# Queries, scores and choice of layer 1 by halves of four heads, and idle products ahead of TensorE's waits

**Trace summary.** One profiled execution on the slowest core, in us unless ns is written; L12 is line 12 of the kernel. 1 busy time (PEld: TensorE's weight loads), 2 busy tenths in 40 slices (PEclk: granted clock), 3 DMA queues, 4 the chain that ended last, 5 costly groups with the idle time before them and its releaser, 6 DMA issues.

```text
span 885.1 us, 7698 instructions; the slowest of 8 cores (859.6 to 885.1 us)
## 1 busy us (share of the span) xinstructions
PE 590.0 (67%) x2634; PEld 315.2 (36%) x2634; DVE 503.0 (57%) x1324; ACT 98.7 (11%) x215; POOL 373.4 (42%) x415
## 2 busy tenths in 40 slices
PE   4999998649999877786666756765326467213234
PEld 3997965625555434332222322221003133100000
DVE  1799434839653675647674577644745321664344
ACT  1331221020100010000100001000100121110000
POOL 3000000425566555656564665565654100266550
PEclk9999997757788899989897999787558567755555
DMA  8997346768899999999999999999998998199994
GB/s 224 348 336 248 123 144 191 192 237 279 299 324 328 328 331 327 316 323 333 325 320 326 299 337 319 332 325 332 319 329 326 321 337 320 51 320 331 318 341 163
DMA packets 64614, 257.17 MB, mean 291 GB/s; under 512 B 7312, under 2 KB 7456, under 8 KB 58560
## 3 DMA queue, kind: packets, MB, share of 16 engines
q0 software_dynamic: 55648, 202.02, 69.2%
q1 hardware_dynamic: 8928, 54.66, 18.5%
HBM read 256.52 MB, written 0.13 MB: 290 GB/s over the span
## 4 chain that ended last, share of the span: by engine, by line
DMA 33%; PE 30%; DVE 12%; POOL 11%; issue 9%; another core or an unknown queue 3%; ACT 2%; SPq 1%; POOLq 0%; DVEq 0%
DMA u_rows<-u_dram,expert 19%; DMA v_rows<-v_dram,expert 12%; PE ps L716 11%; POOL u_rows L373 6%; POOL v_rows L373 5%; PE ps L418 3%; PE ps L431 3%; PE ps L665 2%; DMA raw<-stream_dram 2%; DVE tmp L1064 2%; DVE u_rows L1319 2%; PE ps L483 1%; PE ps L720 1%; PE ps L612 1%
## 5 line engine op out<-in xcount | busy, mean ns | idle before, releaser
L1319 DVE SCALAR_TENSOR_TENSOR u_rows<-u_rows,ps 128x1024 f32<-128x1024 f32 x192 | 232.7, 1220 | 227.8 <-DMA u_rows<-u_dram,expert 166.6
L716 PE MATMUL ps<-v_rows,weight 128*128 128x512 f32 x512 | 283.9, 710 | 98.8 <-DVE weight L1332 50.1
L373 POOL DMA_INDIRECT u_rows<-u_dram,expert x192 | 182.4, 950 | 226.2 <-DVE expert L1296 152.5
L373 POOL DMA_INDIRECT v_rows<-v_dram,expert x192 | 181.5, 945 | 190.1 <-PE ps L716 91.0
L716 PEld LDWEIGHTS ps<-v_rows,weight 128*128 128x128 f32 x512 | 111.1, 226 | 264.5 <-issue 176.5
L720 PE MATMUL ps<-v_rows,weight 128*32 128x256 f32 x512 | 63.5, 602 | 135.5 <-DVE weight L1332 80.2
L720 PEld LDWEIGHTS ps<-v_rows,weight 128*32 128x32 f32 x512 | 14.1, 137 | 184.2 <-DMA v_rows<-v_dram,expert 108.9
L939 ACT ACTIVATE gelu<-dot 128x2 f32<-128x2 f32 x96 | 19.3, 203 | 476.3 <-DVE u_rows L1319 343.9
L418 PE MATMUL ps<-xT_t,raw 128*128 128x160 f32 (+1 forms) x288 | 42.9, 309 | 0.0
L418 PEld LDWEIGHTS ps<-xT_t,raw 128*128 128x128 f32 x288 | 41.1, 190 | 1.2 <-issue 0.2
L1332 DVE TENSOR_SCALAR weight<-ident,gelu,gate 128x128 f32<-128x128 f32 x128 | 39.7, 361 | 1.8 <-ACT gelu L939 1.8
(11 more groups left out here) (283 smaller groups left out, 581.8 us busy)
## 6 DMA issues: line engine op xcount, KB each, us to landing
raw<-stream_dram SPq DMA_DIRECT2D x45, 1024.0 KB, 16.9
u_rows<-u_dram,expert POOLq DMA_INDIRECT x192
v_rows<-v_dram,expert POOLq DMA_INDIRECT x192
ln_par<-ln_dram SPq DMA_DIRECT2D x4, 512.0 KB, 11.7
keys_t<-keys_dram SPq DMA_DIRECT2D x2, 1024.0 KB, 16.2
xT_t<-xT_dram SPq DMA_DIRECT2D x4, 256.0 KB, 8.3
raw<-stream_dram SPq DMA_DIRECT2D x2, 512.0 KB, 10.5
ln_par_b<-ln_b_dram SPq DMA_DIRECT2D x4, 256.0 KB, 13.6
```

The costliest lines, as they stand in the source:

```text
L373: pool.indirect_dma_start(to[:, n % ROWS, :], None, table, bass.IndirectOffsetOnAxis(ap=B.expert[:, u, k:k + 1], axis=0)).then_inc(arrived ...
L716: last = pe.matmul(acc[:, f], B.weight[:, n % ROWS, :], row[:, f], start=first, stop=end, skip_group_check=True)
L1319: dve.scalar_tensor_tensor(r, r, 1.0, h, ALU.mult, ALU.mult, accum_out=B.dot[:, u, k:k + 1]).then_inc(dots, 1)
```

**Starting point.**

| what | before |
|---|---|
| measured, median of 3 runs | 889.97 us (884.56 to 894.86) |
| the profiled execution's own time | 886.79 us |
| its span on the slowest core (core 7) | 885.1 us |
| spans of the 8 cores | 859.6 to 885.1 us |
| mean granted TensorE clock of the cores | 0.773 to 0.821 |
| busy share PE, DVE, POOL, ACT (core 7) | 67%, 57%, 42%, 11% |
| chain that ended last, by engine | DMA 33%, PE 30%, DVE 12%, POOL 11%, issue 9% |

**Computes.**

```python
h = x
for l in range(DEPTH):                      # DEPTH = 2; SEQ = 256, D_MODEL = 1024
    if l < N_A_LAYERS:                      # layer 0
        mix = _hgrn2(h, hg_w_in[l], lb_all[l], hg_norm_w[l], hg_w_o[l])
    else:                                   # layer 1: 16 query heads, 4 key/value heads, window 128
        mix = _swa_sink(h, k_sh, v_sh, sw_w_q[jb], sw_sinks[jb], sw_w_o[jb], cos, sin)
    h = _layernorm(DN_ALPHA * h + mix, ln_mix_g[l], ln_mix_b[l])
    h = _layernorm(DN_ALPHA * h + _peer(h, peer_w_q[l], peer_sub_keys[l], peer_u[l], peer_v[l]),
                   ln_ffn_g[l], ln_ffn_b[l])
    if l == N_A_LAYERS - 1:
        k_sh, v_sh = _shared_kv(h, w_kv, cos, sin)

def _peer(h, w_pq, sub_keys, u_tab, v_tab): # 8 heads, 2 x 128 sub-keys, 16384 experts, top 16
    q = (xf @ w_pq).reshape(T, PEER_HEADS, 2, PEER_HALF)
    s = jnp.einsum('thcd,hckd->thck', q, sub_keys)
    s1, i1 = lax.top_k(s[:, :, 0], K)
    s2, i2 = lax.top_k(s[:, :, 1], K)
    cand = (s1[..., :, None] + s2[..., None, :]).reshape(T, PEER_HEADS, K * K)
    cidx = (i1[..., :, None] * NK + i2[..., None, :]).reshape(T, PEER_HEADS, K * K)
    top_s, j = lax.top_k(cand, K)
    idx = jnp.take_along_axis(cidx, j, axis=-1)
    gate = jax.nn.softmax(top_s, axis=-1)
...
    a = jnp.einsum('td,thkd->thk', xb, u_tab[ib])
    w = gb * jax.nn.gelu(a, approximate=False)
    return jnp.einsum('thk,thkd->td', w, v_tab[ib])
```

**Patch.** In layer 1 the queries are no longer formed in one block of 512 columns. Their eight weight units are loaded in another form: unit n of the first four holds the first 256 columns of each part for two of the eight blocks of the sum, the other four hold the second 256. Queries, copy, transposes, copy, scores and copy go once for the first half (four heads) and once for the second, in other banks; the spread of h stands between them. VectorE's choice of the first heads waits for the first half alone (`sc_copied` 5), that of the second heads for 6. The load of layer 1's keys moves ahead of the loads of these weights. And a helper `keep_busy(n, bank)` puts n products of the identity with itself (128x128, into a bank that nothing reads) ahead of eleven waits of TensorE: two groups in layer 0 ahead of its queries (10 and 2), nine between the layers (5, 8, 1, 4, 16, 3, 5, 8, 1).

```diff
--- before.py
+++ after.py
@@ -76,6 +76,7 @@
 
 SLOTS = 32
 GROUP = 2
+Q1_BANKS, Q1_TURN, Q1_SCORES = (5, 4), (6, 3), (7, 6)
 NG = SLOTS // GROUP
 UNITS = 6
 A_UNITS = 4
@@ -319,13 +320,16 @@
                 load(u)
             sp.wait_ge(row_ready, 4)
             load_ln_b(2)
-            for u in range(U_PQ1, U_PQ1 + 4):
-                load(u)
-
             sp.wait_ge(sc_ready, 4)
             sp.dma_start(B.keys_t[:], keys[1]).then_inc(keys_in, 16)
-            for u in range(U_PQ1 + 4, N_UNITS):
-                load(u)
+
+            for n in range(8):
+                half, i = divmod(n, 4)
+                u = U_PQ1 + n
+                sp.wait_ge(unit_done, u - RING + 1)
+                sp.dma_start(ring[:, u % RING, :].rearrange("p (j c) -> p j c", j=2),
+                             stream[U_PQ1 + 2 * i:U_PQ1 + 2 * i + 2, :, half * D:(half + 1) * D].rearrange(
+                                 "j p c -> p j c")).then_inc(w_in[u % RING], 16)
             sp.wait_ge(row_ready, 5)
             load_ln_b(3)
             sp.wait_ge(row_ready, 6)
@@ -437,6 +441,12 @@
 
             def two(bank, n):
                 return lambda c: ps[:, bank, c * 256:c * 256 + n]
+
+            def keep_busy(n, bank):
+
+
+                for _ in range(n):
+                    pe.matmul(ps[:, bank, 0:P], ident[:], ident[:], start=True, stop=True)
 
 
 
@@ -653,8 +663,10 @@
 
             pe.wait_ge(folds, 1)
             pe.wait_ge(keys_in, 16)
+            keep_busy(10, 5)
             turn_a(2, 1)
             whole_b(1, 1)
+            keep_busy(2, 5)
             pe.wait_ge(hT_ready, 1)
 
             def first_queries(k, cols, done):
@@ -756,8 +768,11 @@
             last.then_inc(a_turned, 1)
 
 
+            keep_busy(5, 3)
             whole_b(2, 4)
+            keep_busy(8, 3)
             turn_b(6, 4)
+            keep_busy(1, 3)
             pe.wait_ge(hT_ready, 4)
 
             kv_w = [unit(U_KV + i) for i in range(2)]
@@ -772,6 +787,7 @@
                 quarter_unit(U_WQ + k, k, 2, lambda dc: B.hT[:, dc, P:])
             pe.wait_ge(kvb_copied, 1)
             pe.matmul(ps[0:OWN, 5, :], fold[:], C.kv_sum[:], start=True, stop=True).then_inc(kvb_done, 1)
+            keep_busy(4, 3)
             pe.wait_ge(roped, 2)
             for g in range(GRP):
                 last = pe.transpose(ps[0:HD, 6, g * P:(g + 1) * P], C.q_row[:, g * HD:(g + 1) * HD], ident[:])
@@ -788,11 +804,13 @@
                                  C.q4T[0:HD, kv].rearrange("p g t -> p (g t)"),
                                  B.kT2[0:HD, kv, :], start=True, stop=True)
             last.then_inc(logits, 1)
+            keep_busy(16, 3)
             pe.wait_ge(probs, 1)
             for kv in range(KVH):
                 pe.transpose(ps[:, 6, kv * P:(kv + 1) * P], B.prob[:, kv, 0:P], ident[:])
                 last = pe.transpose(ps[0:OWN, 7, kv * P:(kv + 1) * P], B.prob[:, kv, P:], ident[:])
             last.then_inc(p_turned, 1)
+            keep_busy(3, 3)
             pe.wait_ge(p_read, 2)
             for kv in range(KVH):
                 v = slice(KV + kv * HD, KV + (kv + 1) * HD)
@@ -810,28 +828,38 @@
                 quarter_unit(U_O1 + k, k, 2, lambda dc: aoT[:, dc, :])
 
 
+            keep_busy(5, 3)
             whole_b(3, 2)
+            keep_busy(8, 3)
             turn_b(4, 5)
+            keep_busy(1, 3)
             pe.wait_ge(hT_ready, 5)
-            for dc in range(DC):
-                w = unit(U_PQ1 + dc)
-                for q in range(PARTS):
-                    last = pe.matmul(ps[q * OWN:(q + 1) * OWN, 5, :], B.hT[:, dc, P:], w[:, q * 512:(q + 1) * 512],
-                                     start=(dc == 0), stop=(dc == DC - 1), skip_group_check=True)
-                last.then_inc(unit_done, 1)
-            pe.wait_ge(q1_copied, 1)
-            for c in range(4):
-                last = pe.transpose(ps[:, 6, c * P:(c + 1) * P], C.q1_row[:, c * P:(c + 1) * P], ident[:])
-            last.then_inc(q1_turned, 1)
-            pe.wait_ge(q_copied, 9)
             pe.wait_ge(keys_in, 32)
-            for j in range(4):
-                for n in range(4):
-                    c = 4 * n + j
-                    last = pe.matmul(ps[n * OWN:(n + 1) * OWN, 7, j * NKEYS:(j + 1) * NKEYS], q1_t[:, c, :],
-                                     B.keys_t[:, c, :], start=True, stop=True)
-            last.then_inc(sc_ready, 1)
-            spread_b(hps_1)
+
+            for half in range(2):
+                for i in range(4):
+                    w = unit(U_PQ1 + 4 * half + i)
+                    for j in range(2):
+                        dc = 2 * i + j
+                        for q in range(PARTS):
+                            last = pe.matmul(ps[q * OWN:(q + 1) * OWN, Q1_BANKS[half], 0:QUART], B.hT[:, dc, P:],
+                                             w[:, j * D + q * QUART:j * D + (q + 1) * QUART], start=(dc == 0),
+                                             stop=(dc == DC - 1), skip_group_check=True)
+                    last.then_inc(unit_done, 1)
+                pe.wait_ge(q1_copied, half + 1)
+                for c in range(2):
+                    last = pe.transpose(ps[:, Q1_TURN[half], c * P:(c + 1) * P],
+                                        C.q1_row[:, half * QUART + c * P:half * QUART + (c + 1) * P], ident[:])
+                last.then_inc(q1_turned, 1)
+                pe.wait_ge(q_copied, 9 + half)
+                for j in range(2):
+                    for n in range(4):
+                        last = pe.matmul(ps[n * OWN:(n + 1) * OWN, Q1_SCORES[half], j * NKEYS:(j + 1) * NKEYS],
+                                         q1_t[:, 4 * n + 2 * half + j, :], B.keys_t[:, 8 * half + 2 * n + j, :],
+                                         start=True, stop=True)
+                last.then_inc(sc_ready, 1)
+                if half == 0:
+                    spread_b(hps_1)
             for k in range(SLOTS):
                 add_row(5, k, acc_1)
             whole_b(4, 2)
@@ -1009,13 +1037,17 @@
 
 
             copy_turned_b(5, 4)
-            act.wait_ge(unit_done, N_UNITS)
-            act.activation(C.q1_row[:], ps[:, 5, :], ACT.Copy).then_inc(q1_copied, 1)
-            act.wait_ge(q1_turned, 1)
-            act.activation(q1_t[:].rearrange("p (j c) t -> p c j t", c=4),
-                           ps[:, 6, :].rearrange("p (c j t) -> p c j t", c=4, j=PARTS),
-                           ACT.Copy).then_inc(q_copied, 1)
-            copy_scores(5, 7, 0)
+            for half in range(2):
+                f = slice(half * QUART, (half + 1) * QUART)
+                act.wait_ge(unit_done, U_PQ1 + 4 * half + 4)
+                act.activation(C.q1_row[:, f], ps[:, Q1_BANKS[half], 0:QUART], ACT.Copy).then_inc(q1_copied, 1)
+                act.wait_ge(q1_turned, half + 1)
+                act.activation(q1_t[:].rearrange("p (j c) t -> p c j t", c=4)[:, 2 * half:2 * half + 2],
+                               ps[:, Q1_TURN[half], 0:2 * P].rearrange("p (c j t) -> p c j t", c=2, j=PARTS),
+                               ACT.Copy).then_inc(q_copied, 1)
+                act.wait_ge(sc_ready, 5 + half)
+                act.activation(B.sc[:, 0, 2 * half:2 * half + 2].rearrange("p c k -> p (c k)"),
+                               ps[:, Q1_SCORES[half], 0:2 * NKEYS], ACT.Copy).then_inc(sc_copied, 1)
             exp_gates(5)
             for g in range(5 * NG, 6 * NG):
                 gelu(g)
@@ -1251,7 +1283,7 @@
                 if u == 0:
                     dve.wait_ge(sc1st_copied, h1)
                 else:
-                    dve.wait_ge(sc_copied, u)
+                    dve.wait_ge(sc_copied, u + (h0 if u == 5 else 0))
                 c = slice(2 * h0, 2 * h1)
                 top16(B.val, B.ix_u, B.sc[:, u % 5], B.cut, range(2 * h0, 2 * h1))
                 if u < A_UNITS:
```

**Forecast.** The prediction took full DMA engines (share 0.97, 321 GB/s) to bound the kernel from layer 1's first gather on. Its terms, 6 + 4 + 1 - 1.5 = 9.5 us, took 890 to 880.5 us, range 873.5 to 887.5.

**Effect.** The edit saved 1.1% of the run time.

| | before | changed |
|---|---|---|
| measured on one chip, median of 18 runs each | 890.6 us | 880.39 us (877.79 to 887.07) |
| ratio, 95% interval | | 0.989 (0.9871 to 0.991) |
| spans of the 8 cores in the profiled execution | 859.6 to 885.1 us | 865.2 to 877.5 us |
| granted TensorE clock, mean of each core | 0.773 to 0.821 | 0.810 to 0.832 |

The changed kernel is 10.2 us faster by the medians, 8 to 11.5 us by the interval.

What follows compares the result with a forecast made beforehand.

Steps and rivals of the forecast that it cites:

- 6 + 4 + 1 - 1.5: Gains in us from split queries, idle products between the layers and in layer 0, less overrun waits: 9.5 us.
- The halves: 6 us at the full clock, or 4.5 us at the lower one: Layer 1's queries: the first heads' choice needs only the first half, ready after 6.3 us instead of 12.5.
- The idle products between the layers: 4 us: Stage before layer 1's queries, mostly at 1.2 GHz: holding TensorE at 2.4 GHz gives back perhaps 4 us.
- these small products: Small products of 730 to 735 us: held at 2.4 GHz they give back up to 3 us.
- Three things that were counted on: At 2.4 GHz: output projection (L612) gives back 1.3 us, attention's queries 1.5, logits and transposes 1.
- Idle products that overrun their waits: 1.5 us lost: 16 idle products before a 5.46 us wait take 6.8 us at the half clock, 1.4 us too long.
- The strongest way to slower: Clock stays low, idle products overrun every wait, added instructions are fetched late: split's 4.5 us eaten, end at 893 us.
- Layer 0: 1 us: Idle products in layer 0 may give 1 us by the same rise of TensorE's clock.
- The load of keys finds idle time.: Layer 1's key load, moved ahead of the weights, finds idle time; no size given.
- is ready some 8 us later: Layer 1's second half of queries: ready inside the first choice's 9.7 us, so it costs nothing.
- its weights have landed by then: Layer 1's second-half query weights are in place in time, so the second half costs nothing.
- A gather that starts earlier moves the end by about as much.: From layer 1's first gather on, DMA engines are full (share 0.97, 321 GB/s), so earlier gathers move the end about equally.

**Why the prediction was right, and where it was right by luck.**

The change made the kernel 10.2 us faster (890.6 to 880.39 us); 9.5 us had been forecast. The sign and the sum were right. The main cause is the halves: the choice of layer 1's first heads no longer waits for all of layer 1's query weights, and with the halves alone, without any idle products, the kernel was 4.6 us faster. The idle products add about as much again, but only beside the halves. Of the four terms of the sum, 6 + 4 + 1 - 1.5, the first was read too high, the last did not occur, the second holds for another reason than the one given, and the third is open; one cost was missed.

**The halves: 6 us at the full clock, or 4.5 us at the lower one.** Right in mechanism. With the halves and no idle products the ratio was 0.9948, 4.6 us (2.4 to 6.8 by the interval), and the first choice began 12.8 us after the norm instead of 17.7. The price was read from a row of the same form, 64 products of 128x256 at 4.23 us, taken for the full clock. It was not: in that stretch the granted clock was 0.78 (stretch, us, busy PE, PEld, DVE, ACT, POOL, PEclk, DMA share, GB/s), and without waits at 1.00 the same products took 3.66 us.

```profile
710.00:715.00 5.00, 5.00 (x72) 2.32 (x65) 0.00 (x0) 0.60 (x1) 0.00 (x0) 0.78 1.00 328
```

**The idle products between the layers: 4 us.** Right in size, wrong in why. The stage from norm to norm fell from 38.5 to 34.4 us. But with the queries in one block these products were worth 1.2 us at the end (0.9986, interval 0.9957 to 1.0016), and beside the halves 4.3 to 5.3 us (0.9939 to 0.989, and 0.9948 to 0.9888). By the time of the slowest core alone this difference is within the noise; the mean span of the eight cores, each time against the kernel before on the same chip, shows it: +0.7 us (± 1.4) for these products alone, -3.6 (± 1.3) for the halves alone, -6.6 (± 1.2) for both, 3.7 us more than the sum (± 2.3). The forecast added the terms as if each stood for itself. They do not: the block of queries needs all eight units of weights, and these come when the DMA engines have moved 18.35 MB, 56 to 60 us after the first load is issued, whenever TensorE is ready. With all products and no halves, TensorE stood before the last three units of weights for 0.5, 1.4 and 1.4 us on the slowest core, and the time from the second norm to the first choice grew from 17.7 to 22.2 us. The first half needs only four units. Where the gain beside the halves arises is not shown: the first gather came 3.4 us sooner after the norm than with the halves alone (57.3 against 60.7), but the first dot product 1.9 us later (73.2 against 71.3), and from the norm that closes layer 0 to the end the profiled executions took 176.5 and 176.8 us (medians of the cores; 183.6 before).

What should have been asked of the trace before is when the last load of the stage lands: three of its eight cores already waited 1.6 to 2.1 us for weights in the queries. Here the work hung on a stream of loads that filled the DMA engines (share 0.98 to 1.01), so the time to count was the landing, and TensorE's durations only behind it.

**Which products gained.** On the slowest core the clock was 1.00 where it had been 0.50, up to the small products of the attention's output. By the medians of the cores these small products (64 columns each) fell from 6.52 to 4.16 us (2.4 of the up to 3 us forecast), the keys and values of the attention (16 products of 128x512) from 3.64 to 1.92 us, and the transposes of the probabilities from 1.97 to 1.09 us. Three things that were counted on gained nothing. The logits took 1.35 us before and after. The attention's queries went from 3.8 to 4.0 us, since four cores now waited 0.3 to 1.8 us for their weights. The projection of the attention's output, for which 1.3 us had been forecast, took 5.36 us before and 5.31 us after: it begins behind the small products, and on the slowest core the granted clock fell to 0.74 in the stretch in which they end and was 0.58 in the next one. No run tells whether they are the cause. The Trainium skill, in "TensorE: Matmul & The Clock Gate" (Part 1: The HAM clock gate), says that the clock follows how busy the array was; the idle stretches here agree (0.50 behind 5.46 us of idleness before, 1.00 with idle products in them).

**Idle products that overrun their waits: 1.5 us lost.** Did not happen. The 16 idle products in front of the probabilities took 3.84 us at a clock of 1.00 and ended 1.69 us before these came, on every core. The sum had also mixed two cases: its 6 us hold at the full clock, and these 1.5 us could be lost only at the half one. The strongest way to slower that the forecast named needed a clock that stays at 1.2 GHz, and it did not stay there.

**Layer 0: 1 us.** Not settled. Turning h and the first queries took 6.1 us on every core instead of 8.7 (median of the cores before), but adding these two groups of products changed the ratio from 0.9948 to 0.9939, from 0.9986 to 0.9966 and from 0.9888 to 0.989: 0.8, 1.8 and -0.2 us gained, each inside its interval. The mean span of the eight cores leans to more: 2.0, 2.3 and 2.8 us gained in the same three pairs (± 2.1, 1.8 and 3.2), each pair from two chips.

**"The load of keys finds idle time."** It did not. It was issued at 704.15 us on the slowest core, and the DMA share was 1.02 and 0.98 in the stretches around it. TensorE never waited for the keys, and no run prices the move.

**The second half "is ready some 8 us later" and "its weights have landed by then": wrong, and the cost that was missed.** In the changed kernel the second scores came 14.5 us after the first on the slowest core (the second choice began 14.8 us after the first by the median of the cores, 9.4 before), and VectorE stood idle for 5.10 us in between. The gathers began 8.8 us sooner after the norm that closes layer 0 (57.5 against 66.3 us), but the first dot product only 2.4 us sooner (73.6 against 76.0), since the dot products stand behind both choices. So the places for gathered rows filled up and GpSimd waited 7.83 us for the first one to come free. On this core 3.3 us of that are a longer second choice (13.3 us to the first dot product, 10.0 to 10.2 on the other seven), whose cause the trace does not show:

```profile
768.28 0.94 POOL L377 DMA_INDIRECT v_rows<-v_dram,expert  x1 [0.27 <-issue]
777.05 0.94 POOL L377 DMA_INDIRECT u_rows<-u_dram,expert  x1 [7.83 <-DVE u_rows L1351]
```

The cause is the form of the new loads and not their order. A unit of half the columns is two pieces of 4 KB per partition, each half of a row of 8 KB, and in the second half of the stage, where such units move, the busy engines fell to 151 to 257 GB/s in stretches. With the same order and the same bytes in pieces of 8 KB the throughput did not dip, TensorE's waits fell from 5.4 us (median of the cores) to none on five cores, the first dot product came 66.2 us after the norm, and the kernel took 870.05 us, a ratio of 0.9845 (0.9808 to 0.9882) to the kernel before, where the changed kernel stood at 0.9872 (0.9814 to 0.993) beside it. Leaving out the four late loads altogether gave the same picture (66.3 us, 0.9855). By the ratios 2.4 to 4 us of the change's gain were given back here; the intervals overlap, so this size is not shown. That the sum still met the measured time is partly chance: the halves alone gave 4.6 us where 6 had been added up, the 1.5 us of overruns did not come, and this loss is in none of the terms.

**"A gather that starts earlier moves the end by about as much."** It did not hold here: it would need free places and rows that are used up. In the changed kernel 8.8 us of earlier gathers left the stage from first gather to end 4.1 us longer (120.2 against 116.1 us, medians of the cores); with the loads of 8 KB it was 117.0 us.

**What to carry to other kernels.**

Before pricing a faster engine, find the last load of the stage and when it lands. Where the work waits for a stream that fills the DMA engines, as here, what gives time back is to need less of the stream first; the speed of the engine counts after that. When work is cut in halves, lay the operands out in memory in the order of use, so that a load keeps its long runs, and look at GB/s beside the DMA share: here a share near 1 stood beside 151 GB/s as well as 399. An early start is worth what the next consumer can use: check the first dot product and not only the first gather.

**What the runs showed of the hardware that was not expected.**

- Loads of 1 MB with two pieces of 4 KB per partition, each half of a row of 8 KB, moved 151 to 257 GB/s in stretches at a DMA share near 1 (changed kernel, core 1); the same bytes in pieces of 8 KB moved 295 to 399 GB/s in the like place. The Trainium skill, in "DMA: Bandwidth & Descriptors" (Latency and other measured facts), tells of low rates in copies whose rows of the partitions lie at large powers of two, and calls the mechanism an inference; its pitches begin at 512 KiB, and here the pitch is 8 KB with every other 4 KB left out. No run here tells the length of the piece from the addresses that it leaves out.
- In the kernel before, TensorE was busy for 5.00 of 5 us with products of 64 columns at a granted clock of 0.50 (730 to 735 us, core 7), where it had been since an idle wait of 5.46 us. In the changed kernel the clock stood at 1.00 as the same products began and was 0.74 in the stretch in which they ended (725 to 730 us, core 1). With idle products of 128x128 in front, it was 1.00 in the wait of 5.5 us ahead of them; with the halves and no idle products it was 0.50 to 0.51 there (core 5).
